# A hybrid decoder layer on eight cores: constants issued by another engine, a one-element copy ahead, and the leading weight in two halves

## The chip, the cores and the metric

The kernel runs as one program on the 8 cores of one Trainium2 chip. The metric is the device time of the slowest core in microseconds (us). PE is TensorE's matmul engine, DVE is VectorE, ACT is ScalarE, POOL is GpSimd, SP is SyncE; SP, ACT and POOL also issue DMAs, each from its own queue (SPq, ACTq, POOLq).

## The reference, cut to what matters

One layer: a combined input projection `h = x @ w_in` whose columns go to two token mixers, a dilated sliding-window attention (8 heads) and a gated linear recurrence (HGRN2, 4 heads, 128x128 state), then gates, an output projection and a LayerNorm. It is computed for one prompt of 2048 tokens and for eight samples of 8 new tokens.

```
h = jnp.einsum('btd,de->bte', x, w_in)
qa, ka, va, ga, qb, fb, ib, gb = jnp.split(h, IN_SPLITS, axis=-1)
f = lb + (1.0 - lb) * jax.nn.sigmoid(fb)      # lb = cumsum(softmax(lb_param))
S_t = diag(f_t) S_{t-1} + (1 - f_t) i_t^T     # per head, o_t = S_t^T q_t
```

What the change touches is the beginning of this: the first pieces of x and of the forget gate's weight (the columns `fb`), and the loading of small constants.

## The kernel before, in words

Each core computes the recurrence over the whole window and the outputs of 256 prompt tokens and 8 sample tokens. Projections are done in fp32 by splitting each operand into a rounded part "hi" (fp32r) and the rest "lo", and adding three products (hi·hi, hi·lo, lo·hi).

All input of the projections comes in *pieces*, listed by `plan()` in the order in which they are used. The first twelve (`first_pieces`) are x piece 0 of the first slab of 256 tokens, then the weight piece f0, then x pieces 1, 2 and 3, then f1, f2, f3, then the four x pieces of the second slab. An x piece is 128 x (2 x 256), two of the eight k blocks of 128 input channels, 256 KB; a weight piece is 128 x 1024, all eight k blocks of 128 output columns, 512 KB. In this text x0 to x3 are the x pieces of the first slab.

A piece goes through four hands, each in the order of the list:

- SyncE (L1776) issues its DMA into one of five staging buffers (`raw` has three, `more` two). From the sixth piece (f1) on it waits until the piece that used the buffer before is split: f1 waits for x0, f2 for f0, f3 for x1.
- ScalarE (`round_piece`, L904) waits for the landing (`raw_landed`) and writes the hi part with a Copy; it counts up `hi_done`.
- VectorE (`rest_of_piece`, L1174) waits for `hi_done` and writes the lo part, a subtraction; it counts up `split_done`. The pieces of the i weight are split by GpSimd instead (L1560).
- TensorE waits for a count of `split_done` (the helper `split`): since the count is one for all pieces, waiting for x1 means waiting for x0, f0 and x1.

TensorE's work is a list of groups. ("F", s, m) is the forget-gate projection of slab s for two of the four heads: `columns` (matmuls on L467) is called for f0 and then f1 in ("F", 0, 0), for f2 and f3 in ("F", 0, 1), 24 matmuls of 128 x 256 each: for each of eight k, three products. Two more F groups (second slab), an own-token group ("O", 0) and the groups ("I", 0, 0) and so on (L478) follow. The first transposes by TensorE (L523, `turn_keys`) come behind ("I", 0, 0), and behind a wait for all constants.

ScalarE first waits for VectorE's memset of `table` (`one_set`), issues two DMAs of the bias table (L1079) and then seven DMAs of constants (L1082: lbp, ident, masks, smask, ng_col, lng, lnb), then rounds the pieces. The load of its function table comes before its first activation. The constants are first read by VectorE in `bounds` (L1179), behind the split of f3.

Late in the kernel, when the projections end, SyncE loads the state (L1784) and then issues the strips of the attention bias (L1730), the cache and the value tiles (L1736, L1737, L1747); TensorE's value product of the attention (L690) waits for them. The column sums of the LayerNorm (L802) are near the end.

Of the kernel before, what the change touches and what calls it, by code (L numbers as in the profile page):

```python
# [16 lines left out]
F32 = mybir.dt.float32  # L17
F32R = mybir.dt.float32r
U8 = mybir.dt.uint8
ALU = mybir.AluOpType  # L20
# [6 lines left out]
KD = D // P  # L27
# [204 lines left out]
def build(nc, a, o):  # L232
# [15 lines left out]
    with ExitStack() as whole:  # L248
# [82 lines left out]
        const, sig_done, gated = sems("g", "const", "sig_done", "gated")  # L331
# [115 lines left out]
        with nc.Block() as block:  # L447
            @block.tensor
            def _(pe):
# [9 lines left out]
                def columns(g, out, X, n, kind, w_kind, w_num, slot, c0=0):  # L459

                    w = tiles_of(slot)
                    split((w_kind, w_num))
                    for k in range(KD):
                        if k % 2 == 0:
                            split((kind[0], kind[1], k // 2))
                        for m, (wp, xp) in enumerate(((0, 0), (0, 1), (1, 0))):
                            mm = pe.matmul(out, w[wp][:, k], X[:, xp, k, c0:c0 + n],  # L467
                                           start=(k == 0 and m == 0), stop=(k == KD - 1 and m == 2))
                    return mm
# [426 lines left out]
            def _(act):  # L896
                def round_piece(x):
                    n, freed = piece_of[x], freed_by(x)
                    r, hi, _ = raw_of(x)
                    buffer, use, _ = staged(n)  # L900
                    act.wait_ge(raw_landed[buffer], 16 * use)
                    if freed is not None:
                        act.wait_ge(group_done, freed + 1)
                    nc.scalar.activation(hi, r, ACT.Copy).then_inc(hi_done, 1)  # L904
# [172 lines left out]
                act.wait_ge(one_set, 1)  # L1077
                for f in range(2):
                    act.dma_start(table[64 * f:64 * f + BUCKETS, :], a["rel_bias"]).then_inc(table_landed, 16)  # L1079
                for dst, src in ((lbp[:], a["lbT"]), (ident[:], a["ident"]), (masks[:], a["masks"]), (smask[:], a["smask"]),  # L1080
                                 (ng_col[:], a["norm_g"].rearrange("o d -> d o")), (lng[:], a["ln_g"]), (lnb[:], a["ln_b"])):
                    act.dma_start(dst, src).then_inc(const, 16)  # L1082
                for x in first_pieces:
                    round_piece(x)
# [81 lines left out]
            def _(dve):  # L1166
                tt, stt = nc.vector.tensor_tensor, nc.vector.scalar_tensor_tensor

                def rest_of_piece(x):
                    if x[0] == "i":  # L1170
                        return
                    r, hi, lo = raw_of(x)
                    dve.wait_ge(hi_done, piece_of[x] + 1)
# [545 lines left out]
            def _(sp):  # L1719
# [49 lines left out]
                for n, x in enumerate(pieces):  # L1769
# [6 lines left out]
                    sp.dma_start(r, source_of(x)).then_inc(raw_landed[buffer], 16)  # L1776
# [99 lines left out]
```

## Time and profile before

| | us |
|---|---|
| three timed runs, median (lowest, highest) | 534.29 (531.81, 536.29) |
| the profiled execution, its own time | 533.58 |
| its span on the slowest core, core 0 | 531.7 |
| spans of the eight cores | 526.7 to 531.7 |
| PE busy on core 0 | 491.7 (92%) |
| PE before its first matmul | 9.48 |

Times in rows count from the first instruction of the core shown. A row of the timeline gives start, length, engine, line, operation, its tiles and shape; behind it stands, in brackets, the idle time before it and what ended it. The granted clock is TensorE's, as a share of its full clock.

### The profile page before, as it was taken

To read this page: it belongs to the slowest core of one execution; us is meant where nothing else is said; L and a number is where in the kernel's file an instruction comes from. 1 tells how busy PE (TensorE), PEld (TensorE's weight loads), DVE (VectorE), ACT (ScalarE), POOL (GpSimd) and SP (SyncE) were. 2 spreads that over 40 slices of the span, in tenths; PEclk is the share of its full clock that TensorE was granted. 3 is DMA by queue.
4 is the path that set the end of the run, shared out by engine and by line. 5 is a ranking of instruction groups with operands and counts; after the bars stand their busy time and mean duration, and the time that the engine had idled before them with its cause. 6 is when DMAs were issued, how large, how long until landed. Compare 5 with 4: busy or idle time off the path is not lost.

```text
span 531.7 us, 9897 instructions; the slowest of 8 cores (526.7 to 531.7 us)
## 1 busy us (share of the span) xinstructions
PE 491.7 (92%) x4198; PEld 430.8 (81%) x4198; DVE 223.4 (42%) x424; ACT 172.7 (32%) x341; POOL 107.9 (20%) x133
## 2 busy tenths in 40 slices
PE   2997999999999999999999999999999849999980
PEld 2996899897898989989799788998789626778980
DVE  3675525234352351224468453210200263655555
ACT  4642323113131242324451022310521441646223
POOL 1035230000003111110001000000203581248601
PEclk9999999999999999999999999999999986999996
DMA  7882490212128765448461130200437995563502
GB/s 197 245 245 99 141 210 21 80 60 79 55 50 167 176 166 141 130 126 243 122 225 33 41 91 21 100 1 20 139 141 234 247 191 176 170 199 130 81 1 81
DMA packets 37951, 67.49 MB, mean 127 GB/s; under 512 B 6822, under 2 KB 21942, under 8 KB 37524
## 3 DMA queue, kind: packets, MB, share of 16 engines
q1 hardware_dynamic: 30836, 52.27, 33.8%
q0 software_dynamic: 5968, 14.44, 11.4%
q8 instruction: 33, 0.54, 0.5%
q10 hardware_dynamic: 1104, 0.15, 0.2%
q14 instruction: 10, 0.08, 0.1%
HBM read 61.82 MB, written 15.11 MB: 145 GB/s over the span
## 4 chain that ended last, share of the span: by engine, by line
PE 74%; SPq 10%; DVE 5%; DMA 4%; ACT 2%; issue 2%; POOL 2%; ACTq 1%; DVEq 0%; POOLq 0%
PE banks L467 27%; PE banks L478 25%; SPq L1730 5%; SPq L1736 3%; PE banks L777 2%; PE banks L794 2%; DMA v<-vrow 2%; PE banks L534 2%; PE banks L695 1%; PE banks L555 1%; PE banks L671 1%; PE banks L690 1%; SPq L1737 1%; DMA raw<-in_w_f 1%; POOL W L1560 1%
## 5 line engine op out<-in xcount | busy, mean ns | idle before, releaser
L467 PE MATMUL banks<-X,W 128*128 128x256 f32 (+2 forms) x1248 | 158.2, 287 | 9.9 <-DVE W L1174 9.9
L467 PEld LDWEIGHTS banks<-X,W 128*128 128x128 f32 x1248 | 154.6, 191 | 11.2 <-DVE W L1174 10.1
L478 PE MATMUL banks<-W,X 128*128 128x512 f32 (+1 forms) x648 | 156.2, 397 | 3.4 <-POOL W L1560 3.4
L478 PEld LDWEIGHTS banks<-W,X 128*128 128x128 f32 (+1 forms) x648 | 118.7, 186 | 33.3 <-POOL W L1560 4.7
L1174 DVE TENSOR_TENSOR X<-raw,X 128x512 fp32r<-128x512 f32 (+2 forms) x45 | 30.8, 704 | 113.5 <-ACT X L904 113.5
L467 PE MATMUL banks<-Xo,Wo 128*128 128x264 f32 x384 | 49.6, 285 | 0.0
L467 PEld LDWEIGHTS banks<-Xo,Wo 128*128 128x128 f32 x384 | 48.1, 188 | 1.7 <-issue 1.0
L1174 DVE TENSOR_TENSOR Wo<-raw,Wo 128x1024 fp32r<-128x1024 f32 x15 | 19.7, 1312 | 43.6 <-ACT Wo L904 43.6
L938 ACT ACTIVATE fdv<-banks 128x512 f32<-128x512 f32 x16 | 9.6, 598 | 74.9 <-PE banks L478 74.9
L904 ACT ACTIVATE X<-raw 128x512 fp32r<-128x512 f32 (+2 forms) x45 | 27.6, 637 | 11.5 <-DMA raw<-in_x_kv 11.2
L1601 POOL TENSOR_TENSOR wout<-raw,wout 128x1024 fp32r<-128x1024 f32 x8 | 19.3, 2488 | 31.6 <-ACT wout L1035 31.6
L974 ACT ACTIVATE vst<-banks 128x512 f32<-128x512 f32 (+1 forms) x11 | 6.6, 597 | 56.7 <-PE banks L478 56.7
L1581 POOL DMA_DIRECT2D vrow<-vst x11 | 6.1, 557 | 90.1 <-ACT vst L974 90.0
L925 ACT ACTIVATE fb<-banks 128x512 f32<-128x512 f32 x12 | 7.2, 596 | 47.1 <-PE banks L467 42.3
L1174 DVE TENSOR_TENSOR W<-raw,W 128x1024 fp32r<-128x1024 f32 x12 | 14.6, 1224 | 13.5 <-ACT W L904 13.5
L1214 DVE TENSOR_TENSOR_SCAN E<-fb 128x256 f32<-128x256 f32 x24 | 17.4, 766 | 0.4
L1635 POOL DMA_DIRECT2D bias_vec<-fdv x2 | 1.0, 522 | 81.1 <-DVE fdv L1194 81.1
L904 ACT ACTIVATE W<-raw 128x1024 fp32r<-128x1024 f32 x14 | 14.8, 1056 | 6.9 <-DMA raw<-in_w_f 3.9
L904 ACT ACTIVATE Wo<-raw 128x1024 fp32r<-128x1024 f32 x15 | 15.9, 1058 | 1.3 <-DMA raw<-in_w_o 1.3
L1018 ACT ACTIVATE prob<-prob,low 128x768 f32<-128x768 f32 x16 | 14.9, 933 | 3.7 <-DVE low L1327 3.7
L1555 POOL TENSOR_TENSOR own_gb<-own_gb,sgm 128x264 f32<-128x264 f32 x4 | 3.8, 944 | 58.3 <-ACT own_gb L934 58.3
L1025 ACT ACTIVATE probT<-banks 128x256 f32<-128x256 f32 x16 | 6.1, 382 | 28.9 <-PE banks L674 28.8
(247 smaller groups left out, 624.6 us busy)
## 6 DMA issues: line engine op xcount, KB each, us to landing
raw<-in_w_o SPq DMA_DIRECT2D x15, 512.0 KB, 5.4
raw<-in_x_win SPq DMA_DIRECT2D x21, 256.0 KB, 3.4
raw<-in_x_kv SPq DMA_DIRECT2D x16, 256.0 KB, 2.8
raw<-in_w_out SPq DMA_DIRECT2D x8, 512.0 KB, 6.5
out_vwin_s<-in_cache_v POOLq DMA_DIRECT2D x8, 510.0 KB, 12.1
vrow<-vst POOLq DMA_DIRECT2D x10, 256.0 KB, 2.5
raw<-in_w_f SPq DMA_DIRECT2D x4, 512.0 KB, 5.5
out_kwin_s<-in_cache_kT POOLq DMA_DIRECT2D x8, 256.0 KB, 4.8
```

The lines of the kernel that those rows point to most:

```text
L467: mm = pe.matmul(out, w[wp][:, k], X[:, xp, k, c0:c0 + n], start=(k == 0 and m == 0), stop=(k == KD - 1 and m == 2))
L478: mm = pe.matmul(out, X[:, xp, k, c0:c0 + m], rows_of(wp, k), start=(k == 0 and n == 0), stop=(k == KD - 1 and n == 2))
L534: mm = pe.matmul(banks[:, 5, c], khn[:, t, c], v[:, 2 * (s % 2) + t, c], start=(t == 0), stop=(t == 1))
L777: mm = pe.matmul(out, wout[:, k, wp, j * P:(j + 1) * P], x[:, k - 4], start=(k == 4 and m == 0), stop=(k == KD - 1 and m == 2))
L794: mm = pe.matmul(out, wout[:, k, wp, j * P:(j + 1) * P], x[:, k], start=(k == 0 and m == 0), stop=(k == 3 and m == 2))
L904: nc.scalar.activation(hi, r, ACT.Copy).then_inc(hi_done, 1)
L1018: nc.scalar.activation(prob[:, n % 4], prob[:, n % 4], ACT.Exp, bias=low[:, n:n + 1], scale=-1.0, accum_out=den[:, n:n + 1]).then_inc(e_do ...
L1174: tt(lo, r, hi.bitcast(F32), ALU.subtract).then_inc(split_done, 1)
L1214: ins = nc.vector.tensor_tensor_scan(E[:, h, 1:], fb[:, h], fb[:, h], 1.0, ALU.mult, ALU.min)
L1601: ptt(wout[:, k, 1], raw[:, n % RAW], wout[:, k, 0].bitcast(F32), ALU.subtract).then_inc(wo_lo, 1)
L1730: sp.dma_start(strip[rows, u, x, c0:c0 + n], src).then_inc(strip_landed[u], 16)
L1736: sp.dma_start(vd[:, u], vrow[DENSE0:T, w].rearrange("(n p) d -> p n d", p=P)).then_inc(v_landed[u], 16)
```

## The change

Four things are edited. SyncE issues the seven constants, behind the fifth piece (n == RAW + MORE - 1, which is x3) and so ahead of f1. ScalarE does a Copy of the first column of eight rows of `table` into `warm` as its first activation, and waits for it before the DMAs of the bias table. The piece f0 is loaded by two DMAs of 512 columns (k 0 to 3, k 4 to 7), rounded in two activations and split in two subtractions; the first half has semaphores of its own (`half_landed`, `half_hi`, `half_lo`). In the very first `columns` call TensorE waits for x0 and for `half_lo`, and for the whole piece at k = 4.

```diff
+                    if g == ("F", 0, 0) and w_num == 0:
+                        split((kind[0], kind[1], 0))
+                        pe.wait_ge(half_lo, 1)
+                    else:
+                        split((w_kind, w_num))
                     for k in range(KD):
+                        if k == KD // 2:
+                            split((w_kind, w_num))
...
+                    if x == ("f", 0):
+                        r, hi = r[:, 512:], hi[:, 512:]
                     nc.scalar.activation(hi, r, ACT.Copy).then_inc(hi_done, 1)
...
                 act.wait_ge(one_set, 1)
+                nc.scalar.activation(warm[0:8], table[0:8, 0:1], ACT.Copy).then_inc(warmed, 1)
+                act.wait_ge(warmed, 1)
                 for f in range(2):
                     act.dma_start(table[64 * f:64 * f + BUCKETS, :], a["rel_bias"]).then_inc(table_landed, 16)
-                for dst, src in ((lbp[:], a["lbT"]), (ident[:], a["ident"]), (masks[:], a["masks"]), (smask[:], a["smask"]),
-                                 (ng_col[:], a["norm_g"].rearrange("o d -> d o")), (lng[:], a["ln_g"]), (lnb[:], a["ln_b"])):
-                    act.dma_start(dst, src).then_inc(const, 16)
                 for x in first_pieces:
+                    if x == ("f", 0):
+                        act.wait_ge(half_landed, 16)
+                        nc.scalar.activation(W[:, 0, 0, 0:512], staging(piece_of[x])[:, 0:512], ACT.Copy).then_inc(half_hi, 1)
                     round_piece(x)
...
+                    if x == ("f", 0):
+                        dve.wait_ge(half_hi, 1)
+                        tt(lo[:, 0:512], r[:, 0:512], hi[:, 0:512].bitcast(F32), ALU.subtract).then_inc(half_lo, 1)
+                        r, hi, lo = r[:, 512:], hi[:, 512:], lo[:, 512:]
                     dve.wait_ge(hi_done, piece_of[x] + 1)
...
-                    sp.dma_start(r, source_of(x)).then_inc(raw_landed[buffer], 16)
+                    if x == ("f", 0):
+                        sp.dma_start(r[:, 0:512], source_of(x)[:, 0:512]).then_inc(half_landed, 16)
+                        sp.dma_start(r[:, 512:], source_of(x)[:, 512:]).then_inc(raw_landed[buffer], 16)
+                    else:
+                        sp.dma_start(r, source_of(x)).then_inc(raw_landed[buffer], 16)
+                    if n == RAW + MORE - 1:
+                        for dst, src in ((lbp[:], a["lbT"]), (ident[:], a["ident"]), (masks[:], a["masks"]), (smask[:], a["smask"]),
+                                         (ng_col[:], a["norm_g"].rearrange("o d -> d o")), (lng[:], a["ln_g"]), (lnb[:], a["ln_b"])):
+                            sp.dma_start(dst, src).then_inc(const, 16)
```

## Rows read from the trace of the kernel before

**Rows 1.** The page, chain that ended last, share of the span by engine.
```profile
PE 74%; SPq 10%; DVE 5%; DMA 4%; ACT 2%; issue 2%; POOL 2%; ACTq 1%; DVEq 0%; POOLq 0%
```

**Rows 2.** The chain in the first 20 us, core 0: start, us, what.
```profile
1.80 0.45 ACTq L1082
...
5.29 1.28 ACT L904
...
6.59 0.63 ACT X L904
...
8.20 1.24 DVE W L1174
...
9.45 5.97 DMA raw<-in_w_f
```

**Rows 3.** PE in the first 60 us of core 0; then its matmuls from 9.4 to 13.9.
```profile
9.48 7.91 PE L467 MATMUL banks<-X,W 128*128 128x256 f32 x48 [9.48 <-DVE W L1174]
17.81 17.32 PE L467 MATMUL banks<-X,W 128*128 128x256 f32 x144 [0.43 <-DVE W L1174]
...
L467 PE MATMUL banks<-X,W 128*128 128x256 f32 x20 | 4.6, 421 | 9.5 <-DVE W L1174 9.5
```

**Rows 4.** SyncE's queue on core 0, first 20 us.
```profile
0.74 0.40 SPq L1776 DMA_DIRECT2D raw<-in_x_win  x1
1.20 0.41 SPq L1776 DMA_DIRECT2D raw<-in_w_f  x1
...
7.97 2.41 SPq L1776 DMA_DIRECT2D raw<-in_w_f  x3
```

**Rows 5.** Us to landing, core 0: x0 and f0, then x1.
```profile
raw<-in_x_win SPq DMA_DIRECT2D x1, 256.0 KB, 2.8
...
raw<-in_w_f SPq DMA_DIRECT2D x1, 512.0 KB, 5.0
...
raw<-in_x_win SPq DMA_DIRECT2D x1, 256.0 KB, 6.7
```

**Rows 6.** Core 3: two of ScalarE's issues; PE's first matmuls.
```profile
3.71 1.77 ACTq L1082 DMA_DIRECT2D ng_col<-in_norm_g  x1
...
6.46 0.45 ACTq L1082 DMA_DIRECT2D lnb<-in_ln_b  x1
...
11.13 8.36 PE L467 MATMUL banks<-X,W 128*128 128x256 f32 x48 [11.13 <-DVE W L1174]
```

**Rows 7.** VectorE's split of x1; ScalarE on f1 and in `bounds`, core 0.
```profile
9.34 0.69 DVE L1174 TENSOR_TENSOR X<-raw,X 128x512 fp32r<-128x512 f32 x1
...
11.67 1.06 ACT L904 ACTIVATE W<-raw 128x1024 fp32r<-128x1024 f32 x1 [0.95 <-DMA raw<-in_w_f]
...
19.32 0.21 ACT L908 ACTIVATE lbp<-lbp 128x8 f32<-128x8 f32 x1 [1.57 <-DVE lbp L1181]
```

**Rows 8.** Stretches of cores 0 and 3 (last: clock, DMA share, GB/s); ScalarE's queue to 50 us.
```profile
2.00:15.40 13.40, 5.92 (x33) 5.92 (x34) 5.04 (x6) 5.81 (x7) 0.56 (x6) 1.00 0.91 250
...
2.00:17.50 15.50, 6.37 (x33) 6.37 (x34) 4.95 (x6) 5.48 (x7) 0.56 (x6) 1.00 0.79 203
...
q10 hardware_dynamic: 1104, 0.15, 1.9%
```

**Rows 9.** Load of the state and final sums: core 0, then core 3.
```profile
374.34 0.39 SPq L1784 DMA_DIRECT2D S<-in_state  x1
...
516.25 1.16 PE L802 MATMUL banks<-sums,ones 128*128 128x264 f32 x4 [1.21 <-DVE sums L1425]
...
377.32 0.39 SPq L1784 DMA_DIRECT2D S<-in_state  x1
...
512.47 1.16 PE L802 MATMUL banks<-sums,ones 128*128 128x264 f32 x4 [1.21 <-DVE sums L1425]
```

**Rows 10.** PE's wait for v from 400 to 440 us, and the stretch behind it, core 0.
```profile
PE banks L690 <- DMA v<-vrow: 4.8, 1, 4.8
...
440.00:445.00 5.00, 5.00 (x67) 4.67 (x64) 0.78 (x2) 0.00 (x0) 0.41 (x1) 0.50 0.67 193
```

More of the change, by code:

```diff
@@ L330, in build @@
         hi_done, split_done, input_split, group_done, evacuated = sems("g", "hi_done", "split_done", "input_split", "group_done", "evacuated")
-        const, sig_done, gated = sems("g", "const", "sig_done", "gated")
+        const, sig_done, gated, half_landed, half_hi, half_lo, warmed = sems("g", "const", "sig_done", "gated", "half_landed", "half_hi", "half_lo", "warmed")
         one_set, table_landed, table_hi, table_lo, exp_landed, exp_rounded, vec_product, vec_copied, vec_kept, repeated, e_set = sems(
@@ L461, in columns @@
                     w = tiles_of(slot)
-                    split((w_kind, w_num))
+                    if g == ("F", 0, 0) and w_num == 0:
[3 more added lines that the diff above has]
+                        split((w_kind, w_num))
                     for k in range(KD):
+                        if k == KD // 2:
+                            split((w_kind, w_num))
                         if k % 2 == 0:
```

## The prediction

> **What bounds the kernel now.** I read the chain that ended last first: TensorE (PE) holds 74% of it, so the reader should ask what keeps PE from starting and what interrupts it [rows 1]. The change touches only the first 20 us, so I went next to the chain of that stretch, then to the times of PE, SyncE, ScalarE and VectorE there, then to how long the transfers took, and last to whether a delay at the start reaches the end.
>
> The start of core 0: ScalarE issues constants from 1.80 until 5.29, loads its table until 6.57, rounds x piece 0 from 6.59 and the weight f0 behind it; VectorE splits f0 from 8.20 to 9.43; PE starts at 9.48 [rows 2, 3]. Both pieces had been there long before: x0, issued at 0.74, took 2.8 us and landed at 3.5; f0, issued at 1.20, took 5.0 and landed at 6.2 [rows 4, 5]. So at first a sequencer bounds, not a transfer. Then it is a transfer: SyncE may issue f1 only when x0 is split (7.97), f2 when f0 is split (9.45), and f2 needs 5.97 us; it lands at 15.42, is rounded and split (1.06 + 1.24 for a weight piece), and PE, after 48 matmuls, waits 0.43 us for it and goes on at 17.81 [rows 2, 3, 4, 7].
>
> Does this reach the end? Core 3 started PE at 11.13, 1.65 later than core 0 [rows 3, 6]. It loads the state, behind the projections, at 377.32 against 374.34, 2.98 later [rows 9]: what is lost early is still lost at 375. (The stalls of the first I group, around 40 us, wait for splits which hang on the same chain of pieces.) After that it is no longer so: the final column sums start on core 0 at 516.25 and on core 3 at 512.47, the later starter first, because core 0 waits 4.8 us for a tile of v and its granted clock then is 0.50, the lower of two levels, from 440 to 445 [rows 9, 10].
>
> **The change part by part, for core 0.** (a) The seven constants leave ScalarE's queue: its issues from 1.80 to 5.29 are 3.5 us, in core 3 more, 5.1, since one alone took 1.77 and the last ended at 6.91 [rows 2, 6]. (b) The table load (1.28) now stands behind the memset of `table`, from about 0.9 to 2.2. The copy of one column is not in the trace; the nearest row is the 128x8 Exp of 0.21, a bound from below is 0; I take 0.2, to 2.4 [rows 2, 7]. Queued behind its wait are the two issues of rel_bias, which nobody needs before 20 us, and the rounding of x0. The two issues, at 0.45 each, end at 3.3. All of this lies under the 2.8 us in which x0 is on its way, so x0 is now rounded when it lands, 3.54 to 4.17, instead of at 6.59, and is split at 4.9. If that cover were gone (x0 landing at once) the copy would cost its 0.2.
>
> The Trainium skill, page "ScalarE: Activation LUTs", section "What ACT_TABLE_LOAD costs", has 1.28 us plus a drain of 1.38 for a switch of table sets; here the rounding starts 0.02 us behind a load of 1.28 [rows 2], so the sum goes by the row. By the page x0 would be rounded 1.1 us later, and PE's seventh matmul (below) would not move.
>
> (c) The half. SyncE issues x0 at 0.74, both halves of f0 at 1.20 and 1.66, and the other three x pieces 0.46 later than now, until about 3.5. The first half is 256 KB like x0: it lands at the earliest after x0's 2.8 us (4.0), at the latest with the whole of f0 (6.2); I take the middle, 5.1. A rounding of 0.63 and a subtraction of 0.69, the durations of a 512-wide piece [rows 2, 7], bring PE's start to 6.45, 3.0 us earlier. But this start is worth less than it looks: the half carries k 0 to 3, x0 only k 0 and 1, so six matmuls can run (0.22 us each at the early pace: 4.6 us over 20 [rows 3], 1.3 in all). The seventh needs x piece 1, and VectorE splits that behind f0's second half. x1 took 6.7 us from 1.66 and landed at 8.4 [rows 5]. Issued 0.46 later but without the constants beside it, I take 8.0, plus 0.63 and 0.69: 9.3, now with ends of 7.3 (f0's second half the last to land, at 6.0) and 10.0 (as before). PE idles 1.5 us in between. Today the seventh matmul runs at 9.48 + 1.3 = 10.8, so what is won there is 1.5 us (0.8 to 3.5). The extra instructions (one rounding and one subtraction more, about 0.2 and 0.15 by 2 x 0.63 - 1.06 and 2 x 0.69 - 1.24) lie in the wait for x1.
>
> (d) The seven issues stand in SyncE's queue between x3 and f1. From 3.5, at 3.5 us as now, they end at 7.0; core 3's 5.1 us give 8.6. f1 waits for them, no longer for x0's split (4.9), and is issued at about 7.0 instead of 7.97. After 3.7 us (7.97 to the rounding at 11.67 [rows 4, 7]) it lands at 10.7 and is split at 13.0; PE has done 24 matmuls at 9.3 + 18 x 0.22 = 13.3, so it doesn't wait. The next 24 run at 0.12 (144 in 17.32 [rows 3]), if the pace rises as long after a steady start as now: PE is through at 16.3, against 17.4 now.
>
> (e) f2 can be issued at 7.4 instead of 9.45. With today's 5.97 us it is split at 15.7, 2.1 earlier, and PE bounds: 16.3, a gain of 1.5. But the 16 DMA engines are already busy for 0.91 of the time from 2.0 to 15.4 [rows 8]. The bytes stay the same, so filling the gaps brings at most 0.09 x 13.4 = 1.2 us; with no gap filled it is 0. On core 3 the share is 0.79 over 15.5 us, which is up to 3.3 us [rows 8]. The page "DMA: Bandwidth & Descriptors" of the Trainium skill, section "Issuing engines are not separate DMA queues", says that moving an issue saves sequencer time only; by it the constants' load stays, and rival A below follows. The constants are few: 1104 packets, 1.9% of 50 us or about 1 us of engine time [rows 8], and they are first read near 19 us [rows 7], some 5 us after they land even if issued last at 8.6 and as slow as today's x1.
>
> (f) The sum. For core 0 the terms are 1.2 (gaps filled) to 1.5 (PE bound), core 3 has up to 3.3, and the even cores, which end last, lie nearer to core 0. I take 1.6 us, all of it kept up to 375 us and, on average over the cores, to the end. The profiled execution took 533.58 us, 1.9 above its span of 531.7, and 0.7 under the median of the runs, 534.29; the forecast is set against the median: 534.29 - 1.6 = 532.7 us, in 0.8 to 2.4.
>
> **The rivals.** A: the transfers absorb it. For it speaks the share of 0.91 with 250 GB/s; against it core 3's 0.79 and that f1 and f2 are asked for up to 2 us sooner. It gives 0.3, so 534.0 us. Chance 0.18.
>
> B: the whole earlier start is kept, 3.0 us and more, because the cores that start late today (11.13) win the most and the gaps of their transfers close: 530.9 us. Against it stands the one queue of VectorE. Chance 0.11.
>
> C: the late wait changes. Core 0's 4.8 us for v, followed by the low clock, is missing on core 3, and hangs on how the cores' transfers meet around 425 to 440. If the shift releases it, the slowest is core 3's kind: 377.3 - 1.6 + 135.2 (512.47 - 377.32) = 510.9 instead of 516.25, a gain of 5.4: 528.9 us. Chance 0.07. The same in the other direction: a core that starts the stage at 375.7 with core 0's 141.9 us ends 1.4 us later than now, 535.7 us; chance 0.05.
>
> D, slower by the change itself: the constants hold up f1. f1, f2 and f3 stand behind seven issues. f2, issued 0.4 after f1, lands as late as today if f1 is issued at 9.05; from there each us costs one. At core 3's 5.1 us they end at 8.6, short of it; with an issue of 1.77, the longest row, for all seven they would end at 15.9 and cost 6.9 us: 541. A case between, f1 at 11, gives 536.2 us. Chance 0.06.
>
> E: PE stays longer at the lower clock. It ran 4.5 us at 0.22 us a matmul, though the granted clock is shown as 1.00 there; six matmuls, an idle 1.5 us and a new start might count as nothing, which I have assumed already. If they even defer the rise, each us of it costs 0.45, and 2 us more would leave 533.6 us. The page "TensorE: Matmul & The Clock Gate", section "HAM oscillation — how this bites in real kernels", holds waits between short bursts to be the cause of such a fall. Chance 0.05.
>
> **How the numbers follow.** The forecast, 0.8 to 2.4 us gained, gets 0.48; A 0.18, B 0.11, C 0.07 and 0.05, D 0.06, E 0.05. The forecast's range must take in A, B, E and the unlucky end of C, and leaves out most of the rest of C and D: 529.2 to 535.7 us. A change of over 1% (5.3 us), about what a measurement of this kernel can tell from no change, is had on the fast side only from C and the far end of B, 0.07; on the slow side only from D's far end, 0.03; 0.90 stays within.
>
> **What would show it.** Right: a table load near 1 us and ScalarE rounding x0 near 3.6; PE's first matmul at 6 to 7, six matmuls, a gap of 1 to 2 us that ends with VectorE's split of x1; f1 issued at 7 to 8.6 behind seven issues of 3.5 to 5 us; the second F group on core 0 at 16.2 to 17; the first transposes and the load of the state earlier by the same 1 to 3 us on each core. Wrong: f2 landing as late as now (A); a stall in SyncE's constants (D); a v wait that grows or goes (C); or PE without the gap behind six matmuls, which would mean that x1 does not bind and the half is worth its full 3 us.

## The result, and the profile after

The changed kernel took 536.57 us against 534.08 for the kernel before, medians of 22 runs each: a ratio of 1.004, with a 95% interval of 1.0021 to 1.0059. It is slower, by 1.1 to 3.2 us, where 1.6 us less was forecast: 536.57 lies above the top of the forecast's range, 535.7. It was timed once more later, beside other kernels, and gave 1.0038 (1.0011 to 1.0065); the loss is small but it is there.

First the spans of the cores (two of the eight) and the granted clock of each, then the chain that ended last by engine, to be laid beside [rows 1].

```profile
core 0: 528.0 us, clock 0.980
...
core 6: 536.3 us, clock 0.981
```

```profile
PE 71%; SPq 10%; DMA 8%; DVE 4%; ACT 2%; issue 2%; POOL 2%; ACTq 0%; POOLq 0%; DVEq 0%
```

The slowest core is now core 6, where it was core 0. In the chain DMA has 8% where it had 4, and PE 71% where it had 74: more of the end hangs on transfers. Next, PE at the start on core 0 of the changed kernel, and in a fence of its own the third start of core 5. The same stretch of before is [rows 3].

```profile
6.82 1.62 PE L473 MATMUL banks<-X,W 128*128 128x256 f32 x6 [6.82 <-DVE W L1185]
8.98 3.65 PE L473 MATMUL banks<-X,W 128*128 128x256 f32 x18 [0.55 <-DVE X L1188]
14.54 21.66 PE L473 MATMUL banks<-X,W 128*128 128x256 f32 x168 [1.90 <-DVE W L1188]
```

```profile
16.53 19.70 PE L473 MATMUL banks<-X,W 128*128 128x256 f32 x141 [3.30 <-DVE W L1188]
```

PE starts 2.7 us earlier than before. Six matmuls run, then there is the forecast gap until x1 is split (0.55 here, up to 2.25 on the other cores). Then 18 run and a second gap opens, which was not forecast: 1.90 us on core 0, 1.00 to 3.30 on the eight. It ends with VectorE's split of a weight, which is f1. In the kernel before PE went from f0 to f1 without a wait on this core [rows 3]. So the question is why f1 is late. On core 0 of the changed kernel, SyncE's queue, then ScalarE, then VectorE:

```profile
2.60 0.91 SPq L1794 DMA_DIRECT2D more<-in_x_win  x2
3.55 0.43 SPq L1798 DMA_DIRECT2D lbp<-in_lbT  x1
...
6.45 0.43 SPq L1798 DMA_DIRECT2D lnb<-in_ln_b  x1
6.93 2.36 SPq L1794 DMA_DIRECT2D raw<-in_w_f  x3
```

```profile
0.74 1.28 ACT L1086 ACT_TABLE_LOAD   x1 [0.74 <-PEq L1879]
2.03 0.20 ACT L1086 ACTIVATE warm<-table 8x1 f32<-8x1 f32 x1
...
4.21 0.63 ACT L912 ACTIVATE X<-raw 128x512 fp32r<-128x512 f32 x1 [1.97 <-DMA raw<-in_x_win]
5.32 0.63 ACT L1093 ACTIVATE W<-raw 128x512 fp32r<-128x512 f32 x1 [0.48 <-DMA raw<-in_w_f]
...
12.16 1.06 ACT L912 ACTIVATE W<-raw 128x1024 fp32r<-128x1024 f32 x1 [2.04 <-DMA raw<-in_w_f]
```

```profile
13.26 2.56 DVE L1188 TENSOR_TENSOR W<-raw,W 128x1024 fp32r<-128x1024 f32 x2 [2.40 <-ACT W L912]
```

The queues did as forecast: the table load and the copy lie under x0's transfer, the seven constants take 3.4 us of SyncE's time, and f1 is issued at 6.93 instead of 7.97. But its rounding begins at 12.16 instead of 11.67 [rows 7]: 5.2 us after the issue, where it was 3.7. ScalarE had been idle for 2.04 us and was released by the DMA, so the transfer bounds. The other seven cores round f1 between 12.37 and 14.16. Over three executions of each kernel f1 is issued at 7.1 us on the mean instead of 8.7, and lands at 12.9 instead of 12.8: it is asked for 1.6 us sooner and isn't there sooner.

The view by windows shows what the second gap does. Its columns are the stretch, its length, PE's busy time with the number of matmuls, the granted clock, the DMA share and GB/s. Core 0 of the changed kernel, then core 0 of the kernel before:

```profile
13.00:14.00 1.00, 0.00 (x0) 1.00 0.89 303
14.00:15.00 1.00, 0.47 (x4) 1.00 1.10 287
15.00:16.00 1.00, 1.00 (x8) 0.62 0.94 260
16.00:17.00 1.00, 1.00 (x7) 0.50 0.88 322
...
19.00:20.00 1.00, 1.00 (x11) 1.00 0.78 237
```

```profile
13.00:14.00 1.00, 1.00 (x7) 1.00 0.83 295
14.00:15.00 1.00, 1.00 (x11) 1.00 0.99 389
```

Before, PE's pace rises from 7 to 11 matmuls a us at 14. In the changed kernel PE is idle at that moment. The clock then falls to 0.50, which is 1.2 GHz of 2.4, and the pace is 7 a us until 19. Cores 5 and 7 show the same fall. On the other five the column stays at 1.00, and yet the pace is 6 to 8 a us until 16 to 19. Here it is on core 3:

```profile
18.00:19.00 1.00, 1.00 (x7) 1.00 0.56 41
19.00:20.00 1.00, 1.00 (x11) 1.00 0.59 227
```

The column is misleading there. The view prints 1.00 wherever the trace holds no record of the clock, and on each core the first record begins only when the pace rises: at 13.9 on core 0 of the kernel before, at 18.8 on core 3 of the changed one. Over all 160 core starts of this case, the 2781 steps from one matmul on X and W to the next that lie ahead of the first record (without the first step of a burst) take 0.21 us each, as the 362 steps under a record of 0.50 do; under a record of 1.00 the median is 0.12. So PE starts at the lower pace on every core, and the first record tells when the clock rises. In the changed kernel it rises early on cores 0, 5 and 7 (11.8 to 13.6), falls again in the gap or up to 1.2 us behind it, and comes back at 18.7 to 22.7. On core 6 it rises at 13.9 and stays; on the other four it rises for the first time at 18.5 to 19.2.

The rest is best seen in a few moments of each core. The table has their means over the eight cores of one profiled execution (us): PE's start, when its pace rises for good, the end of the first 192 matmuls on X and W, the first transposes, the load of the state, the start of the final sums, and that of the last core. Both kernels were profiled three times; the repeats are the runs again, third, before_b and before_c.

| | start | pace | 192 done | transposes | state | sums | last core |
| --- | --- | --- | --- | --- | --- | --- | --- |
| before, mean of 3 | 10.2 | 15.9 | 35.9 | 48.6 | 375.3 | 514.0 | 516.7 |
| changed, mean of 3 | 6.6 | 18.3 | 36.6 | 48.3 | 375.9 | 515.1 | 518.9 |

The earlier start of 3.6 us is gone by 36, where the changed kernel is 0.7 late. At the transposes it is 0.3 early again, as the stalls before them take up the difference. In the 327 us up to the load of the state it loses 0.8, and behind that, 0.5 on the mean core and 1.6 on the last: together 2.2 us, against 2.1 by the timed ratio. Core 6 of the changed kernel at the end, to compare with [rows 9] (load of the state, final sums), then its wait for v, and the clock there [rows 10]:

```profile
377.55 0.39 SPq L1806 DMA_DIRECT2D S<-in_state  x1
...
521.05 1.16 PE L808 MATMUL banks<-sums,ones 128*128 128x264 f32 x4 [1.21 <-DVE sums L1439]
```

```profile
PE banks L696 <- DMA v<-vrow: 6.6, 1, 6.6
```

```profile
440.00:445.00 5.00, 0.88 (x9) 0.56 1.06 194
```

Core 6 is late at the state and has the long v wait as well, the pair of things that rival C's bad direction described. In the kernel before the late core 3 didn't have that wait. It is a wait that decides: in each of the 20 profiled executions of this case the last core is one that waited over 1 us for v. In the changed kernel 18 of 24 cores did, before 14 of 24. From the load of the state to the final sums such a core takes 140.3 us (changed) or 140.9 (before), the others 135.8 or 135.6.

And the middle. PE's waits between 60 and 372 us on core 2 of the changed kernel, and how long the three late pieces of kv x took to land there between 230 and 300:

```profile
PE banks L561 <- DVE fdv L1288: 1.7, 1, 1.7
PE banks L484 <- ACT sgS L923: 0.9, 1, 0.9
```

```profile
raw<-in_x_kv SPq DMA_DIRECT2D x3, 328.0 KB, 9.5
```

In the kernel before the same view of core 2 has the first wait alone, and its kv pieces land sooner (the third, issued just ahead of the window, took 5.0 us):

```profile
PE banks L555 <- DVE fdv L1274: 1.3, 1, 1.3
```

```profile
raw<-in_x_kv SPq DMA_DIRECT2D x2, 328.0 KB, 6.3
```

That isn't so on every core: on its neighbour, core 3, three of the four late pieces took 7.8 to 9.1 us in the kernel before already. What changed is that both cores of the pair now have the long landings.

### The profile page after: what moved, and what is told of

It is laid out like the page before. It is cut to its first block, busy times and chain, and to the rows that moved or that the text cites. A ratio compares the mean times of both kernels' runs of the same rounds, so it can differ in the third digit from the quotient of the medians.

```text
span 536.3 us, 9902 instructions; the slowest of 8 cores (526.7 to 536.3 us)
## 1 busy us (share of the span) xinstructions
PE 491.6 (92%) x4198; PEld 430.8 (80%) x4198; DVE 223.2 (42%) x425; ACT 173.8 (32%) x343; POOL 107.6 (20%) x133
## 4 chain that ended last, share of the span: by engine, by line
PE 71%; SPq 10%; DMA 8%; DVE 4%; ACT 2%; issue 2%; POOL 2%; ACTq 0%; POOLq 0%; DVEq 0%
PE banks L473 25%; PE banks L484 24%; SPq L1744 5%; SPq L1750 3%; DMA raw<-in_x_kv 2%; DMA v<-vrow 2%; PE banks L783 2%; PE banks L800 2%; PE banks L540 2%; PE banks L701 1%; PE banks L561 1%; PE banks L677 1%; DMA raw<-in_w_f 1%; PE banks L696 1%; DMA raw<-in_x_win 1%
## 5 line engine op out<-in xcount | busy, mean ns | idle before, releaser
L1188 DVE TENSOR_TENSOR Wo<-raw,Wo 128x1024 fp32r<-128x1024 f32 x15 | 19.6, 1310 | 44.6 <-ACT Wo L912 44.6
L1188 DVE TENSOR_TENSOR W<-raw,W 128x1024 fp32r<-128x1024 f32 (+1 forms) x12 | 14.1, 1179 | 14.1 <-ACT W L912 14.0
L912 ACT ACTIVATE W<-raw 128x1024 fp32r<-128x1024 f32 (+1 forms) x14 | 14.4, 1029 | 11.6 <-DMA raw<-in_w_f 5.7
L912 ACT ACTIVATE Wo<-raw 128x1024 fp32r<-128x1024 f32 x15 | 15.9, 1058 | 1.4 <-DMA raw<-in_w_o 1.4
```

The lines of the kernel that those rows point to most:

```text
L1188: tt(lo, r, hi.bitcast(F32), ALU.subtract).then_inc(split_done, 1)
```

## The experiments

They come in five groups; kernels of a group share their runs of the kernel before. Ratios are against it, with 95% intervals.

**Which part costs: no_half, const_back, hold_x1, hold_f1.** The first has the change without its halves (f0 in one DMA, one rounding, one subtraction). The second has the halves, and the constants on ScalarE again. The other two are the changed kernel with PE held back ahead of its first group, until x1 or until f1 is split.

The wait of no_half, whose half's DMA, rounding and subtraction are out likewise; then hold_x1; hold_f1 has `split(("f", 1))` in that place, and const_back has SyncE's loop of constants behind ScalarE's rel_bias:

```diff
-                    if g == ("F", 0, 0) and w_num == 0:
-                        split((kind[0], kind[1], 0))
-                        pe.wait_ge(half_lo, 1)
-                    else:
-                        split((w_kind, w_num))
+                    split((w_kind, w_num))
...
+                split(("xw", 0, 1))
                 for n in range(NGR):
```

> The changed kernel without its halves: f0 comes, is rounded and split whole, and PE starts when all of f0 is split; the constants stay in SyncE's queue and the copy stays. Theory 1 (the broken start keeps PE at the slow pace): PE starts near 8 us, runs the first 24 matmuls with hardly a gap, its pace rises by about 14 to 15 us and the first transposes come at 46.5 to 47.5 us on the median core, against 48.5 with the halves; the ratio to the kernel before is 0.998 to 1.000. Theory 2 (f1 lands late behind the constants, whatever PE does before it): PE still waits 1 to 3 us for f1, the transposes stay at 48 to 49 and the ratio at 1.003 to 1.005.

> The changed kernel with the seven constants issued by ScalarE again, behind the copy and the bias table's two DMAs, from about 3.1 to 6.6 us; halves kept. Theory 2: f1 is issued at 5.5 to 6, as soon as x0 is split, and lands 1 us or more before the 12.2 to 14.2 of the changed kernel; but x0's rounding waits for ScalarE's issues until 6.6, so PE starts near 8.5. Then the transposes come at 47 to 47.5, ratio 0.998 to 1.001. Theory 1: PE starts so late that x1 is split right behind, no gap stands behind six matmuls, the pace rises by 14; same time. Theory 3 (the start is of little weight, the end is set by how the cores' late transfers meet): ratio 1.002 to 1.006 although the transposes are earlier than in the changed kernel.

> The changed kernel, with PE held until x1 is split, so that the six early matmuls come directly before the other eighteen; nothing else moves. Theory 1 in its form that the first burst starts the climb anew: PE starts at 9 to 10 instead of 6.4 to 6.9, waits less for f1 (0 to 1.5 us instead of 1 to 3.3), and its pace rises 2 to 4 us earlier than the 19 to 22 us of the changed kernel; transposes at 47.5 to 48.3, ratio 1.000 to 1.002. Theory 2: the pace rises where it does now, the transposes are unchanged within 0.3 us, ratio 1.003 to 1.005. If the early matmuls were worth their time, this would be slower than the changed kernel by 1.3 us, ratio 1.006.

> The changed kernel, with PE held until f1 is split (about 13.3 to 14.5 us), so that it starts once and does not stop. Theory 1: the pace rises 4.5 to 6 us behind that start, at about 19 us, no later than in the changed kernel where the pace rises at 19 to 22 although PE started at 6.4 to 6.9; PE has 24 matmuls more to do behind it, about 24 x 0.2 us less what it idled, so the transposes come at 50 to 51 and the ratio is 1.004 to 1.009. If the rise came at 19 in both, the early start is shown to add nothing to the climb. Theory 2 without theory 1: the climb is a matter of its own, ratio 1.010 or more.

Measured: no_half 0.9973 (0.9952 to 0.9993), const_back 1.0042 (1.0013 to 1.0072), hold_x1 1.0012 (0.9989 to 1.0036), hold_f1 1.0112 (1.0076 to 1.0148). Core 0's PE rows in no_half, then in const_back (both views end at 20); then one us of hold_f1, whose PE starts at 16.27 on core 0 and never idles behind that:

```profile
9.97 10.21 PE L467 MATMUL banks<-X,W 128*128 128x256 f32 x63 [9.97 <-DVE W L1173]
```

```profile
8.69 5.46 PE L473 MATMUL banks<-X,W 128*128 128x256 f32 x24 [8.69 <-DVE W L1188]
15.29 4.88 PE L473 MATMUL banks<-X,W 128*128 128x256 f32 x39 [1.14 <-DVE W L1191]
```

```profile
21.00:22.00 1.00, 1.00 (x7) 1.00 0.36 137
```

Without halves PE starts later and runs on. The 192 matmuls end at 35.2 on the mean (34.8 when it was run again), the best of all versions so far, and the kernel is slightly faster than before. With halves there is a gap ahead of f1 and the kernel is slower, with the constants ahead of f1 in SyncE's queue or back on ScalarE. So the halves are the costly part. They also make f1 late: on the mean it is issued at 7.1 and lands at 12.9 in the changed kernel, at 6.7 and 12.0 in no_half and its repeat. hold_x1 keeps the halves and gives up the early start: of the 0.4% lost it has 0.1, though its interval overlaps the changed kernel's. The broken start is not the whole cost either. hold_x1 starts PE at 10.0 and ends the 192 at 35.6, close to no_half's 9.8 and 35.2, and is still 0.4% slower (0.2% slower than no_half when that was run again); its middle, from the transposes to the state, took 328.1 us against 326.7. What the halves have to do with that is open. hold_f1 is slower than was expected (1.004 to 1.009) and is the bound on the other side: a PE that starts with everything at hand (at 14.0 to 16.3) still runs 3.4 to 5.8 us at 7 matmuls a us; the slow pace comes behind any start, and starting later only moves it.

**Filling the gaps: fill_gaps, fill_whole, and the other two parts: const_late, copy_only.** The fillings are matmuls of ones into a bank not yet in use, ahead of the first group and in the gaps (fill_gaps: 20, 10 and 14 of them, in the changed kernel; fill_whole: 30 and 12, in no_half). const_late puts the constants behind f3. copy_only has just the copy: constants on ScalarE, f0 whole. First the filling, n matmuls in each place, then const_late:

```diff
+                pe.wait_ge(ones_set, 1)
+                    for _ in range(n):
+                        pe.matmul(banks[:, 7, 0:P], ones[:], ones[:], start=True, stop=True)
...
-                    if n == RAW + MORE - 1:
+                    if n == RAW + MORE + 2:
```

> The changed kernel, with TensorE multiplying a tile of ones into an unused bank where it would stand idle: 20 such 128x128 matmuls ahead of the first real one, 10 behind the first six, 14 behind the first 24. The output does not depend on them. Theory 1 (the broken start holds the pace down): the pace is up before 10 us and stays up; PE then waits for transfers only, the last F group of the second slab ends at 33.5 to 35 instead of 37.1 us on average, transposes 0.5 to 2 us earlier than the changed kernel's 48.6, ratio to before 0.996 to 1.000. Theory 2 (f1 and f2 are what is late, not the pace): F ends 0.3 us earlier at most or later, by the fillers that overrun, and the ratio stays at 1.003 to 1.006.

> The version without halves (constants in SyncE's queue, copy kept), with 30 such matmuls of ones ahead of the first real one and 12 behind the first 24. Theory 1: the pace is up before PE's real start (near 9.8), the F groups end at 33 to 34.5 instead of 35.2 us; transposes at 46.5 to 47.5, ratio 0.994 to 0.997. If transfers alone set the transposes (the stalls of the first I group take up what F wins), the transposes stay at 47.6 and the ratio at 0.997.

> The changed kernel with the constants behind f3 instead of behind x3, so that f1 is issued as soon as x0 is split. Theory 2 (the constants hold f1 up): f1 is issued at 5 to 5.5 instead of 7.1 and rounded at 11 to 12 instead of 13.1 on average; PE's second gap shrinks by 1 us or more, and with it the rise of the pace comes 1 us earlier; ratio 1.000 to 1.002. Theory 1b (the DMA engines are full, f1 lands when the bytes before it have gone): f1 is rounded at 12.5 or later though issued 2 us sooner, ratio 1.003 to 1.005. In both the constants land at about 16 to 18 and may hold the bounds of the gate (near 17.5) by up to 1 us.

> Only the copy ahead of the bias table's DMAs; constants in ScalarE's queue, f0 whole. Expected by every theory: the table load leaves the way, x0 is rounded at 6.6 instead of 7.4 (mean of the cores before), PE starts 0.5 to 1 us earlier, ratio 0.997 to 1.000. Beside the run with the constants back and the halves kept (1.0042) it gives the price of the halves a second time: theory 1 says 0.4 to 0.7%; if the halves cost only where the constants are in SyncE's queue, this too is at 1.003 or more.

Measured: fill_gaps 1.0053 (1.0024 to 1.0081), fill_whole 1.0028 (0.9995 to 1.0062), const_late 1.0011 (0.9982 to 1.0039), copy_only 1.0001 (0.9965 to 1.0038). PE on core 0 of fill_gaps, where each matmul of ones shows as two:

```profile
2.57 7.54 PE L820 MATMUL banks<-ones 128*128 128x128 f32 x40 [2.57 <-POOL ones L1641]
9.87 0.97 PE L477 MATMUL banks<-X,W 128*128 128x256 f32 x6
10.68 2.39 PE L820 MATMUL banks<-ones 128*128 128x128 f32 x20
```

The filling was mis-sized by me: 20 matmuls of ones took 7.5 us and pushed the real start from 6.8 to 9.9. But it shows that the pace can be had: the six real ones took 0.97 us instead of 1.62. The time didn't follow, so these two runs don't answer what the pace is worth. const_late on core 0, PE and then the rounding of f1:

```profile
6.55 1.62 PE L473 MATMUL banks<-X,W 128*128 128x256 f32 x6 [6.55 <-DVE W L1185]
10.64 6.80 PE L473 MATMUL banks<-X,W 128*128 128x256 f32 x42 [2.46 <-DVE X L1188]
```

```profile
11.77 1.06 ACT L912 ACTIVATE W<-raw 128x1024 fp32r<-128x1024 f32 x1 [0.60 <-DMA raw<-in_w_f]
```

It issues f1 at about 5 instead of 7 and has it rounded at 12.10 on the mean, against 13.07: of 1.9 us won in the queue one arrives. The gap ahead of f1 is gone on seven of the eight cores, x1's is longer (2.07 us on the mean against 1.46, up to 3.42). It returns some three quarters of the loss by its middle value, though its interval reaches up to the changed kernel's. copy_only is worth nothing that can be measured, and beside const_back, which differs from it by the halves alone, it gives 0.4% as their price by the middle values, with intervals that overlap.

**Again, and the best two: again, whole_again, late_whole, fill_fewer.** again is the changed kernel, whole_again is no_half, late_whole is no_half with the constants behind f3, and fill_fewer is no_half with 16 and 6 matmuls of ones.

The edit of late_whole over no_half:

```diff
-                    if n == RAW + MORE - 1:
+                    if n == RAW + MORE + 2:
```

> The changed kernel once more, for a second profiled execution. If the first one is typical, PE starts at 6.4 to 7, its pace rises at 18 to 21 us on most cores, the last F group of the second slab ends at 36.5 to 37.7 on average, transposes at 48.2 to 49.2; ratio 1.002 to 1.006.

> The version without the halves once more, beside the changed kernel on one chip. If the halves cost time: F ends at 34.8 to 35.8 on average, transposes at 47.3 to 48.3, and the ratio lies 0.003 or more under that of the changed kernel. If the first comparison was luck, the two ratios are within 0.002.

> f0 whole, copy kept, and the constants issued by SyncE behind f3 instead of ahead of f1. Theory 2 in the part that the halves' version with late constants showed (f1 rounded 1 us earlier): f1 is rounded at 11 to 11.5 instead of 12.2 on average, f2 and f3 0.5 us earlier; PE's start is as without halves (9 to 10), and since PE has no gap there anyway the pace rises at the same time: F ends 0 to 0.5 us earlier, ratio 0.996 to 0.999. If the constants, issued at 10 to 14 and landing at 16 to 18, hold the bounds of the gate, the transposes come 0.5 us later instead.

> The version without halves and with fewer matmuls of ones, 16 ahead of the first real one and 6 behind the first 24; before, 30 and 12 of them overran (0.22 to 0.37 us each) and PE came to its real work 1.6 us late. Theory 1: PE starts its real work at 9.5 to 10 with the higher pace already there, goes on to f1 at about 14, F ends at 34.3 to 35, ratio 0.995 to 0.998. If F ends earlier but the transposes don't, the pieces of the i weight set them and the pace is worth nothing here.

Measured: again 1.0038 (1.0011 to 1.0065), whole_again 0.9988 (0.9958 to 1.0019), late_whole 0.998 (0.9954 to 1.0006), fill_fewer 1.0012 (0.9979 to 1.0046). The cost of the halves stands once more. late_whole has the best start: 192 matmuls at 34.1, transposes at 46.3, state at 373.0, each some 2 us ahead of before, and its sums on the mean core at 511.1, 2.9 ahead. But the last core's are at 516.1, 0.6 ahead: it is one that waited for v, 6.4 us. Its time shows little of what its start gains. fill_fewer ends the 192 at 34.6, with the high pace from its first real matmul, and isn't faster either; its last core waited 5.4 us for v. On the mean core an early start of this size is kept to the end in late_whole; on the last core, which sets the time, a wait for v hides it.

**How much of it is the execution, and a suspect in the middle: before_b, before_c, third, no_last_copy.** The first three are the two kernels unchanged, for more profiles. no_last_copy is the changed kernel without GpSimd's last three copies from the cache to the window outputs, near 238 us; it leaves that share of these outputs out. Its edit:

```diff
-                    if i < 2 + SHIFTS:
+                    if i < 1 + SHIFTS:
                         shift_windows(i - 2)
-                pool.wait_ge(copied, 16 * 3 * SHIFTS)
+                pool.wait_ge(copied, 16 * 3 * (SHIFTS - 1))
```

> The kernel before, for a second profiled execution. If its first is typical: PE starts at 9.3 to 11.1 us, F ends at 35.3 to 36.3 on average, transposes at 47.7 to 48.8, the middle (transposes to load of the state) takes 326.7 to 326.9, and at most one of the four pairs is within 1 us.

> The kernel before, a third profiled execution; as for the second. If one of the two has pairs within 1 us, those lose 1 us or more in the middle also in this kernel, and the loss is not bound to the change.

> The changed kernel, a third profiled execution. If the loss in the middle belongs to it: one to three pairs within 1 us, the middle at 327.3 to 328 on average, F end 36.3 to 37.2, transposes 48 to 49.

> The changed kernel without GpSimd's last three copies from the caches to the window outputs (the last of eight shares of the window buffers is left out of the output). They are issued near 238 us, beside the x pieces for which ScalarE and then PE are late. Theory 3a (transfers collide there): the middle falls to 326.7 to 327.0 on average even where a pair is within 1 us, ratio to before 1.000 to 1.003. Theory 3b (the pieces are late for another reason, as the other core's own pieces): pairs within 1 us still lose 1 us or more, ratio 1.003 to 1.005.

Measured: one run each, 534.87, 533.24 and 535.08 us; no_last_copy 1.0016 (0.9987 to 1.0046). The profiles gave the table above. no_last_copy still spends 327.5 us between transposes and state, core 2 even 329.6: these copies are not all that makes the middle longer. Three of its four pairs lose only 0.6 to 0.7 us there, at distances of 0.2 to 0.9 us, so a share of theirs isn't ruled out.

**The idle time ahead of f1 and the clock: fill_six, idle_before.** Read core by core, the fifteen profiled executions without fillings (120 core starts) showed 14 falls of the clock to 0.50 in the first 30 us: 9 on the 24 cores of the three changed executions, 1 on the 24 of before. All 14 stand behind an idle time of 1.74 to 3.30 us ahead of f1; no shorter one was followed by a fall, and one of 1.94 wasn't either. Where the idle time ahead of f1 was shorter, gaps of up to 3.42 us behind the first six matmuls had no fall behind them. The clock records explain both exceptions: the core with 1.94 us had its first record at 17.8, behind that gap, and none of the gaps behind six matmuls lay behind a first record. There the clock had not risen yet and couldn't fall. This was a correlation, so fill_six takes the idle time out of the changed kernel and idle_before puts one into the kernel before. The edits, in this order:

```diff
                     else:
+                        if g == ("F", 0, 0) and w_num == 1:
+                            for _ in range(6):
+                                pe.matmul(banks[:, 7, 0:P], ones[:], ones[:], start=True, stop=True)
                         split((w_kind, w_num))
...
+                    if g == ("F", 0, 0) and w_num == 1:
+                        split(("f", 2))
                     split((w_kind, w_num))
```

> The changed kernel, and behind the 24 matmuls on f0 TensorE does six matmuls of ones into a bank that nobody reads yet, ahead of its wait for f1; they write nothing of the outputs. A matmul of this size took 0.22 to 0.37 us in earlier fillings, so they last 1.3 to 2.2 us and cover most of the idle time before f1 (1.0 to 3.3 us in the three executions of the changed kernel). Theory G, that an idle time of about 1.8 us or more behind the 24 matmuls is what makes the granted clock fall to 0.50: it falls on no core (9 of 24 core starts of the changed kernel had it), and the F groups of the second slab end at 36.1 on the mean, as on the cores without a fall, against 36.6 for all; the time is 0 to 0.5 us under the changed kernel's, a ratio of 1.002 to 1.004 against before. Rival H, that the fall belongs to the early start itself, however the gap is filled: it falls on about 3 of 8 cores as now. For either, if the end hangs on the cores' distances instead, the time says little, and the record of the clock decides.

> The kernel before, with one wait more: behind its 24 matmuls on f0 TensorE waits for the split of f2, not only of f1. Nothing of the change is in it; PE has an idle time of some 3 to 5 us at 14 to 18.5 on each core. Theory G: the granted clock falls to 0.50 on most of the eight cores (6 or more), where the kernel before had it on 1 of 24; the F groups of the second slab end later than before by the idle time, less what the early pace had cost, and by 1.4 us more for the fall, at 39 to 40.5 against 35.9; the time is 2 to 5 us longer, ratio 1.004 to 1.010. Rival H, that the fall needs the early start with its first idle time behind six matmuls: the clock stays at 1.00 on all cores, and the F groups end near 38.5.

Measured: fill_six 1.008 (1.005 to 1.011), idle_before 1.0058 (1.0028 to 1.0088). idle_before by windows, core 0, then fill_six:

```profile
16.00:17.00 1.00, 0.00 (x0) 1.00 1.08 279
17.00:18.00 1.00, 0.00 (x0) 0.92 0.73 225
18.00:19.00 1.00, 0.94 (x4) 0.50 0.94 334
19.00:20.00 1.00, 1.00 (x7) 0.50 1.16 197
```

```profile
15.00:16.00 1.00, 1.00 (x11) 1.00 1.23 342
16.00:17.00 1.00, 1.00 (x11) 1.00 1.17 248
```

The clock falls on 8 of 8 cores of idle_before, behind idle times of 2.32 to 4.44 us, and on none of fill_six's. Nothing of the change is needed for the fall, only the idle time on a core whose clock has risen: shown from both sides. But the time went the other way. fill_six ends its 192 matmuls at 36.2, as expected, and is slower all the same (1.002 to 1.004 was expected); its middle grew to 328.6 us, and its last core waited 6.3 us for v. Core 0 lost most, 332.0; PE's waits there between 60 and 376 us:

```profile
PE banks L487 <- ACT sgS L927: 2.6, 1, 2.6
PE banks L564 <- DVE fdv L1292: 2.1, 1, 2.1
```

So the fall is real, costs about 1.4 us where it happens (the 192 end at 37.5 on the 9 cores with it, at 36.1 on the other 15), and it isn't what sets the time at the end.

**What stays open.** In the pairs of cores 0 and 1, 2 and 3, 4 and 5, 6 and 7, I took the distance between their first transposes, and how much longer the worse core's middle is than the 326.7 us of an undisturbed one. Of 76 pairs (all executions but no_last_copy's), the 20 within 1 us of each other lose 2.3 us (0.6 to 5.3), the 27 at 1 to 2 us lose 0.9, the 29 farther apart 0.4. The starts of before spread over 9.3 to 11.8 us and its pairs stand 2.6 us apart; those of the changed kernel lie within 6.2 to 7.3, its pairs 1.1 us apart. That fits a collision of the two cores' own loads of kv x, whose landing goes from 6.3 to 9.5 us on core 2. The wait for v goes with the distance too. In the 80 pairs of all executions the core that comes to the state first waits over 1 us for v in 70, the other core in 25: in 14 of the 25 pairs that are less than 2 us apart at the state, and in 11 of the 55 that are farther apart. When the second core waits as well, a late core gets the long tail, as core 6 did here. It isn't shown: no run set a pair's distance on purpose, and fill_six has three pairs 2.3 to 3.5 us apart which still lose 2.2 to 2.4. The page "HBM Reference" of the Trainium skill, section "Specifications (TRN2)", says that the two cores of such a pair share one memory's bandwidth; no run here tells whether that is where they meet.

## Why the prediction was wrong

**The chain of reasons up to the queues held.** (a) and (b): the table load stood at 0.74 to 2.02, the copy took the assumed 0.20, and x0 was rounded at 4.21 on core 0 and 3.46 to 4.23 on the others, forecast 3.54. (c): PE started at 6.38 to 6.88, forecast 6.45; six matmuls, then a gap that ends with VectorE's split of x1, 0.55 to 2.25 us, forecast 1.5. (d), first half: seven constants in 3.4 us without a stall, f1 issued at 6.93, forecast 7.0. Rival D, a stall in the constants, did not happen.

**The first step that failed is in (d): "After 3.7 us ... it lands at 10.7 ... so it doesn't wait."** The 3.7 us, f1's time from issue to rounding, were carried over from a kernel that asked for f1 a us later; on the mean f1's time from issue to landing went from 4.1 to 5.8 us. With five pieces asked for one behind another and constants among them f1 took 5.2 us and PE waited 1.0 to 3.3 us for it. (The sum behind it has a slip: 13.3 and 24 matmuls at 0.12 make 16.2, not 16.3.) const_late says the same from the other side: of 1.9 us gained in the queue one is lost in flight. The prediction had the row against itself, the DMA share of 0.91 [rows 8], and used it only for f2. That is rival A's mechanism (chance 0.18), met one piece earlier than A had it.

**The second is in the same sentence of (d): "if the pace rises as long after a steady start as now".** The start wasn't steady. The pace rose for good at 18.3 on the mean, not at 14 to 16: on 9 of 24 core starts the clock had risen and fell back to 0.50 with the gap, on the other 15 it first rose at 13.2 to 19.6. This is rival E, which got a chance of 0.05 and a price of 0.45 us for each us of delay. Its price holds: 2.4 us later gives 1.1 us, and the two gaps hold 3.0 us on the mean against 0.4 of idle time before; that makes 3.7 of the 4.3 us which the start lost until 36. (By count, 34.5 of the 192 matmuls ran at the slow pace where 21.5 did before, and 13 times 0.095 us are 1.2.) E was right, against the view's 1.00, that the slow matmuls of the start ran at the lower clock. The chance was far too low, since the gap that does it was taken to be the one behind six matmuls, and it is the one ahead of f1. The page "TensorE: Matmul & The Clock Gate" of the Trainium skill, section "HAM oscillation — how this bites in real kernels", puts such a fall down to the waits between bursts; the trace agrees, with 8 of 8 cores in idle_before.

(e) came true in its first half and was worth nothing: f2 is rounded at 13.50 on core 0 instead of 15.44 (it lands at 15.0 on the mean of the three executions instead of 15.8), but by then PE was bound by f1 and its own pace.

**The third is in (f): "all of it kept up to 375 us".** Three executions of each kernel show 0.3 us ahead at the transposes and 0.6 behind at the state. The argument from core 3 [rows 9], that what is lost early is still lost at 375, held for a late core of one kernel. It said nothing of what happens when all cores move closer together, and the middle, which took 326.5 to 327.2 us on each core in the prediction's own trace, was taken for a constant. What was wrong with the time is mostly this and the last core's tail, where rival C had the wait for v (0.05 for its bad direction): of the 2.2 us at most 0.7 was there when the 192 matmuls ended, and none at the transposes.

**The sum**, put right: start 3.6 us won, 4.3 lost up to 36 (two gaps, the pace, the falls), 1.0 won back up to the transposes, 0.8 lost in the middle, 0.5 behind it, 1.2 more on the last core; 2.2 us lost instead of 1.6 won. All six are measured. The causes of the first two are shown by the runs; that of the middle only fits. The last two go with the wait for v, which more cores have (18 of 24 against 14), and why they have it only fits as well.

**A better version** is the change without its halves, with constants behind f3 or not: 0.9973, 0.9988 and 0.998 in three comparisons. Each is less than half a per cent, and only the first has an interval that leaves out 1. The prediction's 532.7 us is near its time (532.17, 532.59 and 532.94), which is a coincidence of the number: it was forecast for the kernel with the halves, and they are what takes the gain away.

## What to carry to other kernels

An earlier first instruction was worth nothing here, where the second transfer wasn't earlier too: ask of each start what PE does until the next operand, and take that operand's landing from how busy the DMA engines are, not from what it took when it was asked for later. A gap of about two us behind a short run of matmuls can cost the clock on top of itself, so a later start without a gap can be the better one. Where a view prints a full clock, check it against the count of matmuls. And where all cores run the same program, look at their distances: in this case the change that lined them up lost more in the middle and at the last core than it had at the transposes, for a reason that isn't shown. One profiled execution doesn't tell that, so take three.

## What the hardware did that was not expected

- The trace has no clock record until the clock first rises, and the views print 1.00 there. On every core of every kernel without fillings PE ran at 7 matmuls a us (0.21 us each) up to the first record, as under a record of 0.50, and at 11 a us behind it. Where PE's first 24 matmuls ran without a gap, the first record came 2.8 to 6.2 us behind its start; in the three executions of the changed kernel it came 4.9 to 13.4 us behind it.
- Of the 23 idle times of 1.74 us or more that lay behind 24 matmuls, idle_before's eight counted in, 22 had a fall of the clock to 0.50 in them or close behind. The one of the 23 without a fall, and the gaps of up to 3.42 us behind the first six matmuls, lay ahead of the core's first clock record.
- ScalarE's first activation began 0.01 us behind its table load (0.74 + 1.28, then 2.03).
- A fp32 matmul of 128 by 128 shows as two rows: 0.38 us for the pair at the early pace (7.54 / 20) and 0.24 at the later one (2.39 / 10).
